# Summing the squares of a residual on VectorE, and storing the result row by row

### Which function is being tuned?

```python
def rmsnorm(x, g):
    xf = x.astype(jnp.float32)
    y = xf * lax.rsqrt(jnp.mean(xf * xf, axis=-1, keepdims=True) + RMS_EPS)
    return (y * g.astype(jnp.float32)).astype(x.dtype)
...
for i in range(DEPTH):
    hp = rmsnorm(xp, norm_mix_g[i])
    ...
    xp = xp + yp
    fp, fb1 = conv_ffn(rmsnorm(xp, norm_ffn_g[i]), ...)
    xp = xp + fp
```

### What was edited?

Squares of the rows are added up on VectorE in a buffer `acc`, and TensorE sums `acc` over channels once per residual. The row of zeros that opened the sums is gone, the last residual has no squares, the loops of ScalarE and VectorE over a residual's rows are written out, and the output rows are stored one by one from SyncE.

```diff
-        def square(act, k, count):
-
-            if count > 0:
-                act.wait_ge(s_squ, count)
+        def square(act, r, k):
+
+            if k >= 2:
+                act.wait_ge(s_acc, acc0(r) + k - 1)
+            elif acc0(r):
+                act.wait_ge(s_acc, acc0(r))
             act.activation(sq[:, k % 2], x[:, k], ACT.Square).then_inc(s_sq, 1)
 
-        def add_squares(pe, b, ready, start=False, stop=False):
-
-            pe.wait_ge(s_sq, ready)
+        def gather_square(dve, r, k):
+
+            dve.wait_ge(s_sq, sq0(r) + k + 1)
+            if k == 1 and r >= 0:
+                dve.wait_ge(s_squ, r + 1)
+            if k > 1:
+                dve.wait_ge(s_acc, acc0(r) + k - 1)
+            dve.tensor_tensor(acc[:], sq[:, 0] if k == 1 else acc[:], sq[:, k % 2], ALU.add).then_inc(s_acc, 1)
+
+        def sum_squares(pe, r):
+
+            pe.wait_ge(s_acc, acc0(r) + KD - 1)
             for a in range(2):
-                mm = pe.matmul(pst(STAT, a * HT, (a + 1) * HT), ones, sq[:, b, a * HT:(a + 1) * HT],
-                               start=start, stop=stop)
+                mm = pe.matmul(pst(STAT, a * HT, (a + 1) * HT), ones, acc[:, a * HT:(a + 1) * HT],
+                               start=True, stop=True)
             mm.then_inc(s_squ, 1)
...
-        def res_dve(dve, ph, per, g=None, place=None, flat_=False):
-            for i in rounds(dve, 2, ph, place is not None or flat_):
-                for j in range(4):
...
+        def res_dve(dve, ph, per, g=None, place=None, squares=True):
+            r = ph.res
+            for j in range(KD):
+                for e in range(per - 1):
+                    split_lo(dve, ph.c0 + per * j + e + 2)
+                if place is not None and j == KD - 1:
+                    for k in range(KD - 1):
+                        raw_lo(dve, g, k)
+                if squares and j >= 2:
+                    gather_square(dve, r, j - 1)
+                n = ph.n0 + j
+                dve.wait_ge(s_mm, ph.c0 + per * (j + 1))
+                dve.tensor_tensor(x[:, j], x[:, j], pst(n % 2), ALU.add).then_inc(s_ev[n % 2], 1)
+                if squares and j == KD - 1:
+                    gather_square(dve, r, j)
+                if g is not None and (place is None or j == KD - 1):
+                    raw_lo(dve, g, j)
+                split_lo(dve, ph.c0 + per * j + per + 1)
...
         def res_pe(pe, ph, per, rh, rl, ready, row_ready=None, g=None, place=None, lead=None, ...
-            if lead is None:
-                add_squares(pe, 1, sq0(r) + 1, start=True)
...
-                    if opens:
-                        before_sums()
-                        add_squares(pe, 1, sq0(r) + 1, start=True)
-                    pe.wait_ge(s_sq, i * 4 + sq0(r) + 1 + j)
-                    for a in range(2):
-                        mm = pe.matmul(pst(STAT, a * HT, (a + 1) * HT), ones,
-                                       sq[:, (j + 1) % 2, a * HT:(a + 1) * HT], start=False, stop=False)
-                    mm.then_inc(s_squ, 1)
-            if g is None:
-                last_squares(pe, r)
+            if g is None and squares:
+                sum_squares(pe, r)
...
                 if k == CH // 2:
-                    last_squares(pe, q - 1)
+                    sum_squares(pe, q - 1)
...
             weights_in(sp, done, NCHUNK)
+            last = plan[depth - 1, "down"]
+            for k in range(KD):
+                n = last.n0 + k
+                sp.wait_ge(s_ev[n % 2], turns(n) + 1)
+                sp.dma_start(O["x"][:, k], x[:, k]).then_inc(s_out, 16)
...
-            for k in range(KD):
-                add_squares(pe, k % 2, k + 1, start=(k == 0), stop=(k == KD - 1))
+            sum_squares(pe, -1)
...
-            act.dma_start(O["x"], x[:]).then_inc(s_out, 16)
-            act.wait_ge(s_out, 16)
+            act.wait_ge(s_out, 16 * KD)
```

More of the change, by code:

```diff
@@ L156, in build_program @@
         cs = at("cs", [KF, 2 * NS], F32, f.take(4 * KF * 2 * NS))
-        rs2 = at("rs2", [T], F32, f.take(4 * T))
+        at_rs2 = f.take(4 * T)
+        rs2, acc = at("rs2", [T], F32, at_rs2), at("acc", [T], F32, at_rs2)
         assert f.at <= nc.sbuf_usable_end, (f.at, nc.sbuf_usable_end)
@@ L262, in build_program @@
         s_xt, s_xh, s_xl = sem("s_xt"), sem("s_xh"), sem("s_xl")
-        s_sq, s_squ = sem("s_sq"), sem("s_squ")
+        s_sq, s_squ, s_acc = sem("s_sq"), sem("s_squ"), sem("s_acc")
         s_gh, s_gl, s_gu, s_sr = sem("s_gh"), sem("s_gl"), sem("s_gu"), sem("s_sr")
@@ L335, in sq0, with acc0 @@
         def sq0(r):
-            return KD + r * (1 + KD)
-        def squ0(r):
-            return KD + r * (2 + KD)
+            return KD * (r + 1)
+        def acc0(r):
+            return (KD - 1) * (r + 1)
         def norm_behind(layer, name):
@@ L424, in norm_act @@
             act.activation(warm[:], eps[:], ACT.Sqrt)
-            act.wait_ge(s_squ, KD + q * (2 + KD))
+            act.wait_ge(s_squ, q + 1)
             act.activation(to[:], pst(STAT), ACT.Sqrt, bias=eps[:], scale=1.0 / D).then_inc(s_rs, 1)
@@ L473, in rounds, with res_act @@
                     yield i
[L477 to L482, removed]
+        def res_act(act, ph, per, g=None, place=None, lead=None, squares=True):
             r = ph.res
-            if not opened:
-                no_squares(act, ph)
-            for i in rounds(act, 2, ph, place is not None or lead is not None):
-                for j in range(4):
[L488 to L503, removed]
@@ L522, in last_squares @@
-        def last_squares(pe, r):
-            add_squares(pe, 1, sq0(r) + 1 + KD, stop=True)
-        def res_pe(pe, ph, per, rh, rl, ready, row_ready=None, g=None, place=None, lead=None, before_sums=None, part_ready=None):
+            for j in range(KD):
+                if lead is not None and j == 0:
+                    lead()
+                for e in range(per - 1):
+                    split_hi(act, ph.c0 + per * j + e + 2)
+                if place is not None and j == KD - 1:
+                    for k in range(KD - 1):
+                        act.wait_ge(s_gu, place * (KD - 1) + k + 1)
+                        raw_hi(act, g, k)
+                n = ph.n0 + j
+                act.wait_ge(s_ev[n % 2], turns(n) + 1)
+                if squares:
+                    square(act, r, j)
+                if g is not None and (place is None or j == KD - 1):
+                    raw_hi(act, g, j)
+                split_hi(act, ph.c0 + per * j + per + 1)
@@ L527, in res_pe @@
+        def res_pe(pe, ph, per, rh, rl, ready, row_ready=None, g=None, place=None, lead=None, part_ready=None,
+                   squares=True):
             r = ph.res
             parts = down_chunks() if per > 1 else [(0, CH)]
-            if lead is None:
-                add_squares(pe, 1, sq0(r) + 1, start=True)
             if ready:
@@ L1741, in lead @@
                     pe.wait_ge(a_gl, NF * (j + 1))
[L1743 to L1747, removed]
+            res_pe(pe, plan[layer, "out"], 1, ohi, olo, None, None, norm_behind(layer, "out"), None, lead)
         def a_act(act, layer, j):
@@ L1779, in a_dve @@
             rwkv(dve, j, inv_dve, no_chain, prep_dve, first_dve, seq_dve)
-            res_dve(dve, plan[layer, "out"], 1, norm_behind(layer, "out"), None, True)
+            res_dve(dve, plan[layer, "out"], 1, norm_behind(layer, "out"))
         def a_pool(pool, layer, j):
@@ L2410, in _ @@
                 res_pe(pe, plan[layer, "down"], len(down_chunks()), hh, hl, None,
-                       g=norm_behind(layer, "down"), part_ready=(s_hl, conv0[layer, "up"]))
+                       g=norm_behind(layer, "down"), part_ready=(s_hl, conv0[layer, "up"]), squares=layer < depth - 1)
         def history_in(act, layer, name, src):
@@ L2430, in _ @@
             for k in range(KD):
-                square(act, k, k - 1)
+                square(act, -1, k)
             act.wait_ge(s_ev[0], 1)
@@ L2452, in _ @@
                 norm_act(act, n_norm[layer, "ffn"], rstd)
-                no_squares(act, plan[layer, "down"])
                 up_act(act, layer)
                 history_out(act, layer, "up", O["conv_ffn"][layer])
[L2456 to L2459, removed]
-            act.dma_start(O["x"], x[:]).then_inc(s_out, 16)
-            act.wait_ge(s_out, 16)
+                res_act(act, plan[layer, "down"], len(down_chunks()), norm_behind(layer, "down"),
+                        squares=layer < depth - 1)
+            act.wait_ge(s_out, 16 * KD)
             act.wait_ge(s_co, 16 * len(hist_of))
@@ L2480, in _ @@
             split_lo(dve, 1)
+            for k in range(1, KD):
+                gather_square(dve, -1, k)
             for layer, (kind, idx) in enumerate(mixers):
@@ L2497, in _ @@
                 up_dve(dve, layer)
-                res_dve(dve, plan[layer, "down"], len(down_chunks()), norm_behind(layer, "down"))
```

(2 more changed lines are left out.)

### What did one profiled run look like?

How to read it: one execution, slowest core, us unless ns; L and a number is a source line. 1 busy time by engine, 2 the same in 40 slices (tenths; PEclk the granted TensorE clock), 3 DMA queues, 4 the chain that set the end, 5 groups by cost and what they waited for, 6 DMA issues and landing times.

```text
span 3715.7 us, 96042 instructions
## 1 busy us (share of the span) xinstructions
PE 3567.6 (96%) x41213; PEld 3348.4 (90%) x41213; DVE 1826.3 (49%) x2773; ACT 1411.0 (38%) x2408; POOL 424.3 (11%) x570
## 2 busy tenths in 40 slices
PE   6999999999999989899999999999899899999999
PEld 5988879999999855699999999999899787799999
DVE  5645544554245644355533445553374555455532
ACT  3535533443222533244422224442244454244421
POOL 0022220111000000011100101110000222211100
PEclk9999999999999999899999999999999999899999
DMA  3210002222222378322222222222222000122222
GB/s 113 88 45 4 4 25 86 84 80 86 85 80 83 123 297 317 136 82 83 80 88 82 83 75 83 83 83 84 89 69 87 14 4 27 44 82 83 81 88 77
DMA packets 95940, 314.75 MB, mean 85 GB/s; under 512 B 18946, under 2 KB 20226, under 8 KB 94866
## 3 DMA queue, kind: packets, MB, share of 16 engines
q1 hardware_dynamic: 87410, 285.25, 23.6%
q10 hardware_dynamic: 8224, 24.88, 1.8%
HBM read 297.30 MB, written 12.79 MB: 83 GB/s over the span
## 4 chain that ended last, share of the span: by engine, by line
PE 93%; DVE 3%; ACT 2%; issue 1%; DMA 0%; POOL 0%; ACTq 0%; SPq 0%; DVEq 0%
PE ps L410 24%; PE ps L412 23%; PE ps L411 23%; PE ps L1400 6%; PE ps L547 2%; PE ps L958 1%; PE ps L1479 1%; PE ps L463 1%; PE ps L1576 1%; PE ps L1978 1%; PE ps L2077 1%; PE ps L2013 1%; PE ps L2033 1%; PE ps L1069 1%; PE ps L974 1%
## 5 line engine op out<-in xcount | busy, mean ns | idle before, releaser
L410 PE MATMUL ps<-xh,wh 128*128 128x288 f32 x4720 | 1411.5, 299 | 31.6 <-DVE xl L795 31.6
L411 PE MATMUL ps<-xl,wh 128*128 128x288 f32 x4720 | 1394.4, 295 | 0.0
L412 PE MATMUL ps<-xh,wl 128*128 128x288 f32 x4720 | 1389.7, 294 | 0.0
L410 PEld LDWEIGHTS ps<-xh,wh 128*128 128x128 f32 x4720 | 886.5, 188 | 39.0 <-issue 30.1
L385 ACT ACTIVATE wh<-raw 128x1024 fp32r<-128x1024 f32 x415 | 439.2, 1059 | 1253.8 <-PE ps L412 1245.6
L412 PEld LDWEIGHTS ps<-xh,wl 128*128 128x128 f32 x4720 | 890.7, 189 | 0.0
L411 PEld LDWEIGHTS ps<-xl,wh 128*128 128x128 f32 x4720 | 888.1, 188 | 2.5 <-issue 0.5
L392 DVE TENSOR_TENSOR wl<-raw,wh 128x1024 fp32r<-128x1024 f32 x415 | 508.1, 1225 | 545.2 <-ACT wh L385 542.6
L410 PE MATMUL ps<-hh,wh 128*128 128x288 f32 x1536 | 462.7, 301 | 0.0
L412 PE MATMUL ps<-hh,wl 128*128 128x288 f32 x1536 | 455.1, 296 | 0.0
L411 PE MATMUL ps<-hl,wh 128*128 128x288 f32 x1536 | 448.2, 292 | 0.0
(11 more groups left out here) (345 smaller groups left out, 4863.0 us busy)
## 6 DMA issues: line engine op xcount, KB each, us to landing
raw<-in_w SPq DMA_DIRECT2D x415, 512.0 KB, 3.5
kp<-in_cache_k SPq DMA_DIRECT2D x64, 512.0 KB, 5.8
vp<-in_cache_v SPq DMA_DIRECT2D x64, 512.0 KB, 6.0
rkv<-in_wkv ACTq DMA_DIRECT2D x2, 2048.0 KB, 10.1
out_wkvs<-rkv ACTq DMA_DIRECT2D x2, 2048.0 KB, 7.2
x<-in_x ACTq DMA_DIRECT2D x1, 2304.0 KB, 13.1
out_k<-qk ACTq DMA_DIRECT2D x1, 2304.0 KB, 8.2
out_v<-vg ACTq DMA_DIRECT2D x1, 2304.0 KB, 13.0
```

What stands on the lines that cost most here:

```text
L410: pe.matmul(out, w_h, rhs_h, start=(first and k == 0), stop=False)
L411: pe.matmul(out, w_h, rhs_l, start=False, stop=False)
L412: mm = pe.matmul(out, w_l, rhs_h, start=False, stop=(last and k == nk - 1))
```

### How fast was the old version?

| | before |
|---|---|
| median of 3 runs | 3721.04 us (3718.07 to 3727.89) |
| span of the profiled execution | 3715.7 us |
| TensorE products busy | 3567.6 us, 96% |
| VectorE, ScalarE, GpSimd busy | 49%, 38%, 11% |
| chain that ended last | TensorE 93%, VectorE 3%, ScalarE 2% |
| square of a row (L499) | 687 ns, 64 in the residuals |
| addition of a row to x (L516) | 754 ns |
| split of a chunk (L385, L392) | 1059 ns and 1225 ns |
| transfers | weights 512 KB, 3.5 us to landing; the store of x 2304 KB, 6.9 us |

### What did the forecast say?

TensorE was taken to bound the kernel, busy for 96% of the span and carrying 93% of the last chain. The terms summed as 3721 - 55 - 5 - 4 + 5 = 3662 us, range 3650 to 3678.

### What happened to the run time?

Change in run time: -2.2%.

The changed kernel takes 3641.36 us (four runs, 3637.04 to 3644.87) against 3719.56 us before, a ratio of 0.9783 with a 95% interval of 0.9767 to 0.9798: 78 us less where 59 were forecast. The profiled executions span 3635.2 and 3715.7 us, 80 us apart; that of the changed kernel is the fastest of its four runs.

What follows compares the result with a forecast made beforehand.

Steps and rivals of the forecast that it cites:

- The step that failed: Between two projection chunks in the residuals: each row's sum costs TensorE 0.75 us; 73 sums removed give 55 us.
- The count: Sums over channels: of 88, one stays for the start and one for each of seven residuals; 73 go in residuals.
- The wait for the row of zeros: In the two RWKV layers: TensorE's 7.9 us wait for the zero row goes, part may return; 5 us counted.
- The start and the end: At the start the first root comes about 3 us later; at the end, only the last row outstanding saves 4 us.
- The residual prepared in place: At the in-place residual: the change may lose 1 us.
- The RWKV mixers: Ahead of the second RWKV layer: the norm waits for one more add, 1 us.
- The rival: At most of the 64 residual rows, VectorE's adds delay weight splits; TensorE waits 1.5 us each, 3762 us; slower 0.03.

Runs made afterwards that it cites:

- flat loops: The kernel before, with only the loops of ScalarE and VectorE over a residual's rows written out: 3716.84 us over ten runs, ratio 0.9996.

### Why the forecast had the right mechanism and too small a gain

The forecast was 3662 us (3650 to 3678), 59 us less than before; 3641.4 was measured, 78 us less. The direction and the cause were right, and the price of one sum was too low.

**The main cause: TensorE's time for the sums over channels.** TensorE was the limit, and each sum of a finished row stood between two chunks. The kernel before had ten sums in each of its eight residuals, eight rows and the row of zeros twice. Of these 80, seventy lay on the path and went (58 between the first and last rows of the residuals, two at each of six crossings to the next). Each gave back 0.97 us: a row of one chunk came every 7.32 us and now comes every 6.35, a row of three every 18.43 and now 17.45. Together that is 68 of the 80 us between the two profiled executions. With 64 sums put back on TensorE, on constant data and without idle time before them, the changed kernel took 3699.5 us, 58 us more, and its rows stood 7.32 and 18.43 us apart as before.

**The step that failed: "The next projection product starts 0.75 us after the first summing product, in whose place it would have started".** This priced one sum at 0.75 us; it costs 0.97. The start of the one product behind a sum was taken for the end of the sum's cost; but that product is recorded as lasting 0.51 us instead of 0.30, and the one behind it starts 0.35 us later instead of 0.13. Four records 0.242 us apart, which is the distance of the summing records (four of 0.405 us span 1.13), are 0.97. At 70 sums this is 70 x 0.22 = 15 of the 21 us by which the two traces differ beyond the forecast (80 against 59). With 0.97 in place of 0.75 and all else as forecast the sum would have been 3662 - 73 x 0.22 = 3646 us, already below the range. Of the other 6 us the RWKV mixers hold 8, and the smaller terms below, up and down, take 2 back. The trace before held the answer: 7.32 us from row to row, less 48 products at 0.132, leaves 1.0 us.

Why so dear: a product of 288 columns in plain float32 takes two records, 0.485 us, while a product of the split high and low parts takes 0.132. The Trainium skill, FP8 and Floating Point Precision, section "TensorE Precision Notes", says that true float32 makes four passes through the array; the ratio here is 3.7, which agrees roughly.

**The count.** The forecast took 73 sums off the path; 70 were on it. The others stood behind the last product, or where TensorE waits for the second RWKV norm in any case. This made the forecast gain 2 us too large.

**The wait for the row of zeros.** TensorE's 7.9 us of waiting for the row of zeros were put down to the RWKV layers, and 5 of them counted as gain; the trace has them before the output projections of the attention (5.6) and the short convolution (2.3). Beyond the sums, the stretches of these two mixers became 3.5 and 2.6 us shorter, 6 in place of the 5 forecast: wrong in place, and near in size, but no run took the row of zeros away alone, so that its worth is argued and not shown.

**The start and the end.** Square and add alternate at 1.51 us a row (forecast 1.7), and the first product came 2.5 us later (forecast 3). With a store for each row, the end came 4.8 us earlier (forecast 4); with the single store put back the trace again had 8.50 us from the last product to the end and not 3.70, though the median, 3642.14 us, moved by only 0.8.

**The residual prepared in place** (at the end of the attention) was to lose 1 us and lost 3.9. VectorE makes seven low parts and the gathered add before it can add the last row; TensorE stood 2.1 us for the sum, and over the 3.7 us behind it the mean granted clock was 0.58, most of it at the lower of its two levels (1.2 and 2.4 GHz), where it had been 1.00. With the sums put back, TensorE waited there for only 0.2 us and the clock stayed at 1.00.

**The RWKV mixers** were not in the forecast beyond 1 us for one more add ahead of the second one's norm. That loss did not come: from the last row before it to its first weight product it was 17.28 us before and 17.10 after. From the first weight product to the first residual row the first mixer became 4.0 us shorter and the second 3.6. In the first, four traces built on the old kernel took 531.7 to 532.4 us and three built on the changed one 526.2 to 527.7; neither the sums, the loops, the store nor the start, each tried alone, moved it. In the second the kernels meet (527.9 to 530.6 against 526.9 to 527.9). Both kernels have the same granted clock in the first, 0.97. Half of its 4 us is idle time of TensorE before products that waited for nothing that the profile shows, 10.9 us before and 8.9 after; but the kernel with only the start changed had 9.1 us of it and was no shorter. Each kernel has one trace, and the ten runs with flat loops lie up to 15 us apart, so scatter may be a part. The cause of these 8 us is open.

**The rival**, the way to slower, was that VectorE's adds delay the weight splits, so that TensorE waits at most rows. The rows show none of it: with the adds in place every distance between two rows of a residual became 0.97 us or more shorter, but for the last one of the residual prepared in place, which grew from 8.70 to 9.37 us.

### What carries over to other kernels?

On an engine that is the limit, price an instruction by the time from the start of one well ahead of it to the start of one well behind it, or by a whole period (row to row), in both cases less the work that stays. One recorded start right behind a change of form was off here by a quarter of the price (0.75 for 0.97 us). A sum over partitions by products with ones is linear: add the rows on an engine with time to spare, and send one row through TensorE. Where that engine already has a burst of work at the end of a stage, as in the residual prepared in place, the added work went straight into TensorE's wait (2.1 us here).

### What did the runs show of the hardware?

- The product behind four float32 records, which stand 0.242 us apart, was recorded as starting 0.75 us after the first of them, where 4 x 0.242 = 0.97, and as lasting 0.51 us, where others of its form show 0.30. It was the same with the sums on constant data.
- A float32 product of 32 columns still took 0.22 us of TensorE's time between two chunks, against 0.97 for two products of 288: an eighteenth of the columns for nearly a quarter of the price.
- After a wait of 2.1 us between stretches of dense work, the products came 0.24 us apart instead of 0.13 for some 2 us (mean granted clock 0.58 over 3.7 us). With a wait of 0.2 us at the same place the clock stayed at 1.00.
- The first RWKV mixer took 4 to 6 us less in the one trace of each kernel that shares the change than in those of the others (526.2 to 527.7 against 531.7 to 532.4), with the reason open.
